# Reordering the first loads, shifts and splits of the first normalisation in a two-layer diffusion backbone

### Which function is being tuned?

```python
def rms(x):
    xf = x.astype(jnp.float32)
    return (xf * lax.rsqrt(jnp.mean(xf * xf, axis=-1, keepdims=True) + EPS)).astype(x.dtype)

def modulate(x, shift, scale):
    return rms(x) * (1 + scale[:, None]) + shift[:, None]
...
    mod = jax.nn.silu(c) @ p['w_ada'] + p['b_ada']
    mod_c = (jax.nn.silu(c_ctx) @ p['w_ada'] + p['b_ada'])[None]
    sh1, sc1, g1, sh2, sc2, g2 = jnp.split(mod, 6, axis=-1)
    csh1, csc1, cg1, csh2, csc2, cg2 = jnp.split(mod_c, 6, axis=-1)

    h = modulate(x, sh1, sc1)
    hc = modulate(cx, csh1, csc1)
...
    z = h @ p['w_in']
```

### What does the change do?

All scale tiles and x are loaded ahead of the weights and shifts. The shifts are made in batches of 2, 3 and 3 in place of 4 and 4. VectorE makes scale sums 6 and 7 before product 0, and low part 0 right behind product 0 and the split of block 0. ScalarE's split of block 0 stands behind the root. TensorE takes tile 1 ahead of tile 0 in each step, and its two phase ends stand behind the last batch of shifts. In `in_stage` of layer 0 ScalarE frees block 0 (and splits block 2) ahead of the copy of tile 0, on TensorE's signal that block 0 is done.

```diff
-               ("x", 3), ("scale", 5), ("w", 0), ("shift", 0), ("shift", 1), ("w", 1), ("shift", 2), ("shift", 3),
-               ("scale", 6), ("scale", 7), ("shift", 4), ("shift", 5), ("shift", 6), ("shift", 7))
-AHEAD = 6
+               ("x", 3), ("scale", 5), ("scale", 6), ("scale", 7), ("shift", 0), ("w", 0), ("shift", 1), ("w", 1),
+               ("shift", 2), ("shift", 3), ("shift", 4), ("shift", 5), ("shift", 6), ("shift", 7))
+SHIFT_BATCHES = ((0, 2), (2, 5), (5, 8))
...
             def shift_columns(j):
 
+                b = shift_batch(j)
                 pe.wait_ge(S["sh_row"], j + 1)
                 pe.wait_ge(S["newton"], 1)
-                n = 2 * (j % 4)
-                mm(bank(6 + j // 4)[:, n:n + 2], SH_ROW[j % 2], SH_SUM, True, True).then_inc(S["sh_tr"], 1)
+                wait(pe, "sh_add", 2 * (b - 1))
+                n = 2 * (j - SHIFT_BATCHES[b][0])
+                mm(bank(6 + b % 2)[:, n:n + 2], SH_ROW[j % 2], SH_SUM, True, True).then_inc(S["sh_tr"], 1)
...
-                shift_rows(0)
-                for j in range(3):
-                    shift_rows(j + 1)
-                    shift_columns(j)
-                shift_columns(3)
+                def batch(b):
+                    j0, j1 = SHIFT_BATCHES[b]
+                    shift_rows(j0)
+                    for j in range(j0 + 1, j1):
+                        shift_rows(j)
+                        shift_columns(j - 1)
+                    shift_columns(j1 - 1)
+
+                batch(0)
                 for step in range(KT + 2):
-                    for t, k in ((0, step), (1, step - 2)):
+                    for t, k in ((1, step - 2), (0, step)):
...
-                    if step == 0:
-                        shift_rows(4)
-                        for j in range(4, 7):
-                            shift_rows(j + 1)
-                            shift_columns(j)
+                    if step < 2:
+                        batch(step + 1)
                     if step == 1:
-                        shift_columns(7)
+                        end(pe, "pe")
+                        end(pe, "pe")
...
                 if l == 0:
                     first_norm()
-                end(pe, "pe")
-                end(pe, "pe")
+                else:
+                    end(pe, "pe")
+                    end(pe, "pe")
...
-                split_hi(0, 0, 16)
                 act.wait_ge(S["eps_set"], 1)
                 load_root_table()
...
                 op(NRT, NY0, ACT.Square).then_inc(S["y_sq"], 1)
+                split_hi(0, 0, 16)
+                for j in range(*SHIFT_BATCHES[0]):
+                    shift_row(j)
                 split_hi(1, 1, 16)
-                for j in range(4):
-                    shift_row(j)
...
-                        act.wait_ge(S["sh_add"], 2 * (k // 4) + 2)
+                        act.wait_ge(S["sh_add"], 2 * shift_batch(k) + 2)
...
-                    if k == 1:
-                        for j in range(4, KT):
+                    if k in (1, 2):
+                        for j in range(*SHIFT_BATCHES[k]):
                             shift_row(j)
...
-                        if x.last:
+                        split_first = l == 0 and t == 0
+                        if split_first:
+                            used(0, 0, b0 + x.visit)
+                        elif x.last:
                             act.wait_ge(S["block_done"], b0 + x.visit + 1)
...
-                            if x.last:
+                            if x.last and not split_first:
                                 used(0, 0, b0 + x.visit)
...
-                dve.wait_ge(w_loaded[0], 16)
-                split_lo(0, 1)
                 scale_sums(5)
+                scale_sums(6)
...
-                dve.wait_ge(w_loaded[1], 16)
-                split_lo(1, 2)
-                scales(0, AHEAD)
+                scale_sums(7)
+                scales(0, KT)
...
-                for k in range(KT):
+                product(0)
+                shifts(0)
+                dve.wait_ge(w_loaded[0], 16)
+                split_lo(0, 1)
+                low(0)
+                product(1)
+                dve.wait_ge(w_loaded[1], 16)
+                split_lo(1, 2)
+                low(1)
+                product(2)
+                shifts(1)
+                for k in range(3, KT):
+                    product(k)
                     if k == 4:
-                        shifts(1)
...
-                    if k + AHEAD < KT:
-                        scale_sums(k + AHEAD)
-                    if k + AHEAD == KT - 1:
-                        scales(AHEAD, KT)
+                        shifts(2)
+                    low(k - 1)
                 low(KT - 1)
```

More of the change, by code:

```diff
@@ L289, with shift_batch @@
 FIRST_LOADS = (("scale", 0), ("scale", 1), ("x", 0), ("scale", 2), ("x", 1), ("scale", 3), ("x", 2), ("scale", 4),
-               ("x", 3), ("scale", 5), ("w", 0), ("shift", 0), ("shift", 1), ("w", 1), ("shift", 2), ("shift", 3),
-               ("scale", 6), ("scale", 7), ("shift", 4), ("shift", 5), ("shift", 6), ("shift", 7))
-AHEAD = 6
+               ("x", 3), ("scale", 5), ("scale", 6), ("scale", 7), ("shift", 0), ("w", 0), ("shift", 1), ("w", 1),
+               ("shift", 2), ("shift", 3), ("shift", 4), ("shift", 5), ("shift", 6), ("shift", 7))
+SHIFT_BATCHES = ((0, 2), (2, 5), (5, 8))
+def shift_batch(j):
+    return next(b for b, (j0, j1) in enumerate(SHIFT_BATCHES) if j < j1)
 E7_BEHIND = {T: 4, SEQ: 2}
@@ L1589, in shifts @@
             def shifts(b):
-                dve.wait_ge(S["sh_tr"], 4 * b + 4)
-                v = bank(6 + b)[:, 0:8].rearrange("p (j c) -> p c j", c=2)
+                j0, j1 = SHIFT_BATCHES[b]
+                dve.wait_ge(S["sh_tr"], j1)
+                v = bank(6 + b % 2)[:, 0:2 * (j1 - j0)].rearrange("p (j c) -> p c j", c=2)
                 for c in range(2):
-                    a = SH1 + 4 * b
-                    tt(MOD[:, c, a:a + 4], v[:, c, :], ADAB[:, a:a + 4], ALU.add).then_inc(S["sh_add"], 1)
+                    m = MOD[:, c, SH1 + j0:SH1 + j1]
+                    tt(m, v[:, c, :], ADAB[:, SH1 + j0:SH1 + j1], ALU.add).then_inc(S["sh_add"], 1)
                 dve.wait_ge(S["sh_add"], 2 * b + 2)
@@ L1637, in first_norm, with product @@
                 dve.wait_ge(S["newton"], 2)
-                dve.wait_ge(w_loaded[1], 16)
-                split_lo(1, 2)
-                scales(0, AHEAD)
+                scale_sums(7)
+                scales(0, KT)
+                def product(k):
+                    wait(dve, "norm_lo", 2 * (k - 2))
+                    for s0, sn in halves(T):
+                        stt(NU[k % 3][:, s0:s0 + sn], X3[:, k, s0:s0 + sn],
+                            MOD[:, stream(s0), SC1 + k:SC1 + k + 1], NRT[:, s0:s0 + sn], ALU.mult, ALU.mult
+                            ).then_inc(S["norm_u"], 1)
                 def low(k):
@@ L1647, in low @@
                             ALU.add, ALU.subtract).then_inc(S["norm_lo"], 1)
-                for k in range(KT):
-                    if k == 4:
-                        shifts(1)
[L1652 to L1660, removed]
-                    if k + AHEAD < KT:
-                        scale_sums(k + AHEAD)
-                    if k + AHEAD == KT - 1:
-                        scales(AHEAD, KT)
+                product(0)
[11 more added lines that the diff above has]
+                    product(k)
+                    if k == 4:
+                        shifts(2)
+                    low(k - 1)
                 low(KT - 1)
```

### Where does the old version spend its time?

The page is one execution under the profiler, slowest core; times in us unless marked ns, Lnnn a source line. Parts: engine busy times, 40 slices in busy tenths (PEclk is TensorE's granted clock), DMA queues, the critical chain, the costliest instruction groups (busy, mean ns, idle before and its releaser), DMA issues.

```text
span 2355.2 us, 35196 instructions
## 1 busy us (share of the span) xinstructions
PE 2257.1 (96%) x12956; PEld 1882.6 (80%) x12956; DVE 1344.7 (57%) x1959; ACT 937.7 (40%) x1387; POOL 152.9 (6%) x163
## 2 busy tenths in 40 slices
PE   6999988999999999999999989999999999999999
PEld 4788666888888878888888876776788877888887
DVE  7455576566667465435524565646755566645545
ACT  4454656422323243213313345546643334423332
POOL 0113010000000000000000002210100000000000
PEclk8999999999999999999999999999999999999999
DMA  7122010344444211212111231111045552333233
GB/s 286 45 63 72 28 40 20 107 152 131 140 140 128 105 63 63 63 63 63 63 63 63 63 118 63 63 63 58 10 153 178 177 179 72 98 98 95 93 98 116
DMA packets 58626, 221.26 MB, mean 94 GB/s; under 512 B 6721, under 2 KB 6721, under 8 KB 57873
## 3 DMA queue, kind: packets, MB, share of 16 engines
q1 hardware_dynamic: 44496, 160.46, 20.9%
q0 software_dynamic: 14016, 59.26, 7.5%
HBM read 214.45 MB, written 5.24 MB: 93 GB/s over the span
## 4 chain that ended last, share of the span: by engine, by line
PE 85%; DVE 6%; ACT 3%; issue 3%; DMA 2%; PEld 0%; SPq 0%; DVEq 0%; ACTq 0%; PEldq 0%
PE PS L624 83%; PE PS L949 2%; DVE TM L1521 1%; ACT W_hi L1125 1%; DVE F_lo L1518 1%; ACT XY L1125 1%; DMA W_st<-w_all 1%; DVE SM L1767 1%; DVE XY L1521 1%; DVE W_lo L1518 1%; DVE H_lo L1521 1%; ACT TM L1125 1%; PEld PS L624 0%; DMA XY<-x_in 0%; ACT F_hi L1125 0%
## 5 line engine op out<-in xcount | busy, mean ns | idle before, releaser
L624 PE MATMUL PS<-H_hi,W_hi 128*128 128x512 f32 (+1 forms) x2256 | 808.0, 358 | 28.4 <-DVE H_lo L1521 10.4
L624 PE MATMUL PS<-H_lo,W_hi 128*128 128x512 f32 (+1 forms) x2256 | 795.1, 352 | 0.0
L624 PE MATMUL PS<-H_hi,W_lo 128*128 128x512 f32 (+1 forms) x2256 | 793.5, 352 | 0.0
L1518 DVE TENSOR_TENSOR W_lo<-W_st,W_hi 128x1024 fp32r<-128x1024 f32 x278 | 344.1, 1238 | 572.6 <-ACT W_hi L1125 571.3
L1125 ACT ACTIVATE W_hi<-W_st 128x1024 fp32r<-128x1024 f32 x278 | 293.7, 1057 | 824.0 <-PE PS L624 819.2
L624 PEld LDWEIGHTS PS<-H_hi,W_hi 128*128 128x128 f32 x2256 | 428.0, 190 | 102.1 <-issue 32.4
L624 PEld LDWEIGHTS PS<-H_lo,W_hi 128*128 128x128 f32 x2256 | 428.5, 190 | 59.8 <-issue 3.1
L624 PEld LDWEIGHTS PS<-H_hi,W_lo 128*128 128x128 f32 x2256 | 427.7, 190 | 58.6
L624 PE MATMUL PS<-F_hi,W_hi 128*128 128x512 f32 (+1 forms) x968 | 343.2, 355 | 14.9 <-DVE XY L1521 6.7
L624 PE MATMUL PS<-F_lo,W_hi 128*128 128x512 f32 (+1 forms) x968 | 340.4, 352 | 0.0
L624 PE MATMUL PS<-F_hi,W_lo 128*128 128x512 f32 (+1 forms) x968 | 339.2, 350 | 0.0
(11 more groups left out here) (133 smaller groups left out, 2004.5 us busy)
## 6 DMA issues: line engine op xcount, KB each, us to landing
W_st<-w_all SPq DMA_DIRECT2D x278, 512.0 KB, 3.5
RA<-w_mod POOLq DMA_DIRECT2D x40, 512.0 KB, 3.7
TM<-w_mod POOLq DMA_DIRECT2D x40, 512.0 KB, 3.7
FA<-w_ada SPq DMA_DIRECT2D x8, 512.0 KB, 17.1
XY<-bias_na POOLq DMA_DIRECT2D x2, 1792.0 KB, 8.0
XY<-x_in SPq DMA_DIRECT2D x4, 768.0 KB, 12.1
x_spill<-XY POOLq DMA_DIRECT2D x1, 3072.0 KB, 10.4
XY<-x_in POOLq DMA_DIRECT2D x1, 2688.0 KB, 10.8
```

Source lines behind the costliest of these rows:

```text
L624: return nc.tensor.matmul(o, lhsT, rhs, start=start, stop=stop)
L1518: return nc.vector.tensor_tensor(o, a, b, f)
```

### How long did it take before?

| what | value |
|---|---|
| median of 3 runs | 2355.71 us (2355.28 to 2356.12) |
| the profiled execution's own time | 2356.9 us |
| its span | 2355.2 us |
| TensorE matmul busy | 2257.1 us (96%) |
| VectorE busy | 1344.7 us (57%) |
| ScalarE busy | 937.7 us (40%) |
| share of TensorE in the chain that ended last | 85% |

### Did it help?

Run time stayed within half a per cent, down by 0.2%.

| | median us | lowest to highest | runs |
|---|---|---|---|
| kernel before, same rounds | 2357.57 | 2354.09 to 2360.66 | 20 |
| changed kernel | 2352.14 | 2348.77 to 2357.0 | 20 |

The ratio is 0.998, with a 95% interval of 0.9975 to 0.9986. The medians lie 5.43 us apart (2357.57 - 2352.14). The profiled execution of the changed kernel has a span of 2351.0 us, against 2355.2 us. The forecast was 2349.5 us, with 2347.6 to 2351.9 us as range.

A forecast was written before the change was run, and what follows sets the result against it. The prediction took TensorE to bound the stage up to the hand-over. Its savings, 3.9 + 1.7 + 0.6 = 6.2 us, all kept, led to a forecast of 2349.5 us, with a range of 2347.6 to 2351.9 us.

The forecast's parts named there:

- The standstill of TensorE: Layer 0's hand-over to the input projections: TensorE's idle gap shrinks from 4.33 us to about 0.45 us, 3.9 us saved.
- The two k-steps that cover the split: End of tile 1 in layer 0: two k-steps, 2.18 us, still run while ScalarE splits, against 2.54 us plus about 0.1 us.
- The half-speed stretch behind it: Behind layer 0's hand-over, 68 to 72 us: the clock holds without the standstill, saving about 1.7 us.
- The earlier front: Start of layer 0: first product about 2 us earlier than 39.26 us, of which 0.6 us is counted as saved.
- all kept, as the next stages are bound by TensorE: Stages behind layer 0's hand-over: the whole 6.2 us survives to the end, since TensorE bounds them.
- The chance of 0.83 for over 0.2%: Whole kernel: chance 0.83 of being faster by over 0.2%, against 0.15 for within 0.2% and 0.02 for slower.

### Why the direction was right and the time too low

**The main cause.** The changed kernel is faster because ScalarE and VectorE now prepare weight block 2 while TensorE still works on tile 1, in place of behind the phase end and behind the copy and square of tile 0. With these lines alone on the kernel before, it took 2350.10 us against 2356.88 us (ratio 0.9971, 0.9958 to 0.9983). With everything else of the change and without them, it took 2356.47 us (ratio 1.0, 0.9991 to 1.001). The loads, the three batches of shifts, the earlier low part 0 and the new order of the steps contribute nothing that these runs can resolve, to within about 2 us.

**The standstill of TensorE, forecast to shrink from 4.33 us to about 0.45 us.** Right, slightly over-sized: it measured 0.64 us in both traces of the changed kernel, 3.69 us saved against 3.9 us. The two k-steps that cover the split took 2.10 us (forecast 2.18, from an average of 1.09 us over a stretch whose first steps were slower), and ScalarE began 0.18 us behind the last product of block 0 (forecast 0.1). Taking tile 1 ahead of tile 0 in each step leaves two k-steps to cover the split; with the old order, three are left and there was no standstill at all.

**The half-speed stretch behind it, forecast to vanish and give 1.7 us.** Right: the granted clock was 1.00 from 64 to 68 us, where before it was 0.50 in 68 to 70 us and 0.66 in 70 to 72 us. From the first product of block 2 to the low part of block 3 the changed kernel took 8.61 us (71.70 - 63.09) against 10.17 us (77.51 - 67.34), so it was worth 1.56 us. Extra products on TensorE in the standstill of the kernel before, which left the standstill's length to ScalarE and VectorE, took the stretch away too and brought the same landmark forward by 1.55 us: it was the idle TensorE that the clock answered to. The Trainium skill, TensorE: Matmul & The Clock Gate, section "What's actually happening", describes an array clock with two levels, a low one for an idle array and a full one for a busy one; these traces agree, with 0.50 behind 4.33 us of standstill and 1.00 behind 0.64 us.

**The earlier front, forecast as 2 us at the first product and 0.6 us at the end of the two tiles.** The 0.6 us was met in one trace by luck. There the first product came 2.21 us earlier, and the last product of the two tiles started at 62.17 us against 62.73 us, 0.56 us. In a second trace of the same changed kernel it started at 63.25 us, 0.52 us later than before. With the front alone it was 62.03 us, and in two kernels with the old front 62.37 and 62.38 us. So the term is no larger than what the front varies by between executions. The second trace of the changed kernel had a granted clock of 0.61 in 42 to 44 us, the first 0.97. The 2 us at the first product were mostly used up again, it seems, because six shifts now stand behind it where four stood before; two shifts are worth about 1.9 us by estimate, from 2.8 us for three.

**The sum and what it was taken off: here the prediction failed.** It took 6.2 us, "all kept", off 2355.71 us. The time came out at 2352.14 us, 2.64 us above 2349.5 us, in two parts.

The larger part, 1.86 us, is the starting point. 2355.71 us was the median of three runs; 20 runs of the kernel before gave 2357.57 us and spread from 2354.09 to 2360.66 us. The range of -1.9 and +2.4 us held the uncertainty of the mechanism and none for the starting point. With 6.2 us taken off 2357.57 us the forecast would have been 2351.4 us.

The smaller part, 0.77 us, is the gain: 5.43 us by the medians in place of 6.2 us, and the interval of the ratio, about 3.3 to 5.9 us, leaves 6.2 us out. The hand-over and the clock behind it came out 0.35 us smaller than forecast (3.69 + 1.56 against 3.9 + 1.7), and the 0.6 us of the front cannot be told from nothing. The step "all kept, as the next stages are bound by TensorE" put any loss behind the hand-over at nothing. In the profiled pair the lead was 5.81 us at block 3 and 4.26 us at the end; 1.5 us went between 266 and 428 us, with a half-speed stretch at 264 to 268 us that the kernel before did not have. The second trace of the changed kernel had one at 344 us and lost 2.03 us there. The forecast had priced the clock behind the hand-over only. But such losses are no rule: with the hand-over alone the lead was 6.47 us at block 3 and 7.12 us at the end. And the executions of the profiled pair were 2356.9 and 2352.65 us, 4.25 us apart where the medians are 5.43 us apart. How much of the 0.77 us belongs to the front, and how much to lost lead, stays open.

The chance of 0.83 for over 0.2% was too high for an effect of this size: the interval 0.9975 to 0.9986 has the border, 0.998, inside it.

**What stays open.** Whether the stretch that went and the new one are connected. Of six traces, the two that kept the stretch behind the hand-over had no half-speed stretch between 80 and 1400 us. The four without it had one each, at 264, 268, 344 and 1391 us; the last one, in the kernel with the hand-over alone, cost less than 0.1 us at the next landmarks. Four and two are too few to tell a rule from chance, and behind 1400 us all six traces have three stretches or more, partly in different places. Also not settled is whether the hand-over alone is really faster than the full change: 2350.10 against 2352.58 us beside the same runs. The intervals of their ratios overlap (0.9958 to 0.9983, and 0.9967 to 0.9986), but five of the seven runs of the hand-over alone lie under the fastest of the ten of the full change (2350.64 us), and it has no standstill where the full change keeps 0.64 us. Which of the two parts of the hand-over, the earlier end of the phase or the split ahead of the copy, gives how much was not tried.

### What carries over to other kernels?

When two tiles share a stage and one ends earlier, the buffer of the one that ends first is the place to start the next stage's preparation: release it by its own signal, end the phase early where nothing behind it needs the phase, and put the preparation ahead of other work in the preparing engine's queue. Count how many steps of the other tile remain to cover it; three steps of 1.06 us covered a split of 2.6 us, two did not quite. Time saved ahead of a serial chain between engines, such as the batches of shifts, mostly turned into time in that chain here.

When a change is worth a few microseconds in 2,350, set the range by the spread of single runs as well as by the terms of the sum, and take the starting point from as many runs as the result will have. Expect a half-speed stretch that comes or goes to move the total by anything from nothing to 2 us.

### What did the runs show of the hardware?

- A standstill of TensorE costs more than its length: 4.33 us of it was followed by a half-speed stretch worth 1.55 to 1.56 us, measured by removing the standstill and by filling it.
- Work of no use on an idle TensorE (eight matrix instructions, 3.70 us from first to last) kept the clock at full speed: the granted clock was 1.00 in 68 to 70 us, where it had been 0.50.
- The slow clock also came in attention without a long standstill. In the profiled changed kernel TensorE's last wait ahead of it was 0.98 us, and the clock of 264 to 268 us was 0.57. A second execution of the same kernel had the same wait of 0.98 us in the same place and kept 1.00. The Trainium skill, TensorE: Matmul & The Clock Gate, section "What's actually happening", says that the monitor of the clock does not start anew with the kernel, and that the point of the change to full clock therefore varies by 500 ns either way from run to run. The front of the two traces agrees that the point moves, with a granted clock of 0.97 in 42 to 44 us in one and 0.61 in the other, about 1.4 us apart by estimate; part of this is that the work itself stood 0.86 us later in the second (first product at 37.91 against 37.05 us). That the same cause moves a stretch in attention from 264 to 344 us is not shown by any run here.
